# Four row strips for the spread of a gathered token's row, and three shared sum banks, in a decoder layer

## The chip, the cores and the metric

One core of a Trainium2 chip runs the whole layer in one launch. The metric is the device time of that launch in microseconds; before the change it is 2251.37 us, the median of 3 runs (2251.34 to 2253.24).

## The reference, cut to what matters

288 tokens (256 prompt, 32 sample) pass a mixer and then a retrieval of single-neuron experts. The second part is the one that the change touches:

```python
def blk(tb):                                   # tokens x 2048
    q = (tb @ wq).reshape(TOK_BLOCK, 8, 2, 128)
    s = einsum('thpd,hpkd->thpk', q, keys)
    ...                                        # top 16 of each half, then top 16 of the sums, for 8 heads
    eid = i1 * 128 + i2                        # 128 experts of 16384 per token
    g = softmax(fv)
    hid = gelu(einsum('td,ted->te', tb, u_tab[eid]))
    return einsum('te,ted->td', g * hid, v_tab[eid])
```

`u_tab` and `v_tab` have 16384 rows of 2048 values.

## The kernel before

The first 208 tokens (ND) go through all experts as dense products: 16 groups of 8 x 128 experts, for each group 4 quads of U units (sums over 16 chunks of the model width, in `zb`) and 16 V units (in `vb`). Every weight is loaded as float32, split by ScalarE into a high part (`hi`) and by VectorE into the rest (`lo`), and multiplied as float32r in two products, of 416 and 208 columns; a unit is 8 such pairs. The last 80 tokens (NGT) are gathered: beside the dense units, GpSimd's indirect transfers fetch the 128 U rows of a token, one per partition, TensorE spreads the token's own row over 128 partitions (`spread_row`, 512 values at a time into bank `vb[3]`), and VectorE multiplies and sums (`dot`). The V rows of the token are gathered too and multiplied by its weights in `value_token`, four products on four strips of 32 output partitions. The functions `beside(n)` set after which dense unit each of these steps comes, on every engine in the same order; the spread of the next 512 values waits until the dot has read the bank. The four `zb` banks hold two pairs of U sums, the banks `vb[0]` and `vb[1]` the V sums, `vb[2]` the value sums.

Of the kernel before, what the change touches and what calls it, by code (L numbers as in the profile page):

```python
# [101 lines left out]
def chunk_unit(c):  # L102

    return 53 * c // 48 - 8
# [10 lines left out]
def chunks_at(n):  # L115

    return [c for c in range(4 * NGT) if chunk_unit(c) == n]
# [7 lines left out]
def batches_at(n, delay):  # L125

    return [i for i in range(NGT // 8) if chunk_unit(32 * i + 31) + delay == n]
ON_POOL = 2

# [26 lines left out]
def layer_kernel(nc, xT_d, cT_d, glu0_d, w_ada_d, w_in_d, w_out_d, w_q_d, keys_d, u_d, v_d, u_rows, v_rows, ck_d, cv_d,  # L156
# [118 lines left out]
    h_rows = [at(f"h_rows{b}", [ROWS, 2, 512], F32R, (x_at + 14336, peer + 67968)[b]) for b in range(2)]  # L275
    h_tail = at("h_tail", [P, 512], F32R, peer + 72064)
    twice = at("twice", [P, KC, 2, NT], F32, peer + 74112)
    pick = at("pick", [ROWS, NR], F32R, peer + 96768)
# [18 lines left out]
    hid_4 = at("hid_4", [P, 64], F32, rs_at)  # L297
# [8 lines left out]
    with ExitStack() as ctx:  # L306
# [123 lines left out]
        hid_kept = sem("hid_kept")  # L430
# [24 lines left out]
        def ahead_slot(u):  # L455

            if u >= 2 * AHEAD - 4:
                return 12 + u % 4
            return u if u < 4 else (8 if (u - 4) % 8 < 4 else 4) + u % 4

# [205 lines left out]
        def _(pool):  # L666
# [61 lines left out]
            for n in range(20, 32):  # L728
# [6 lines left out]
            pool.wait_ge(hs_turned, 1)  # L735
            pool.tensor_copy(twice[:, :, :, :], hF[:, :, ND + NR:T].unsqueeze(2).to_broadcast([P, KC, 2, NT])) \
                .then_inc(twice_ready, 1)
# [47 lines left out]
            for g in range(1, NG - 1):  # L785
                if 2 <= g < NG - 2:
                    pool.wait_ge(w_ready, PP * g + PP)
                    load_gates(g + 2)
                for n in range(32 * (g - 2), 32 * (g - 1)):
                    for c in chunks_at(n):  # L790
                        t = c // 4
                        if c % 4 == 3 and t + 2 < NGT:
                            pool.wait_ge(dots_done, c + 1)
                            gather(ug[t % 2], u_rows, t + 2, ug_in[t % 2])
                    for t in tokens_at(n):
                        if t + 2 < NGT:
                            pool.wait_ge(token_used, t + 1)
                            gather(vg[t % 2], v_rows, t + 2, vg_in[t % 2])
# [8 lines left out]
        def _(act):  # L807
# [281 lines left out]
            for j in range(KC // 2):  # L1089
                b = j % 2  # L1090
                if j == 2:
# [4 lines left out]
                    for r in (0, NR):  # L1096
                        last = act.activation(pick[r:r + NR, :], ident[r:r + NR, r:r + NR], ACT.Copy)
                    last.then_inc(hs_copied, 1)
# [83 lines left out]
            def gelu(p):  # L1182

                b = p % 2
                act.wait_ge(z_sum, p + 3)
                act.activation(gl[b][:, :, :], zs[b][:, :, :], ACT.Gelu).then_inc(gelu_done, 1)

            def weigh_hi(g, pp, par):

                b, out = pp % 2, w_first[par] if pp == 0 else w_rest[pp - 1]  # L1190
                act.wait_ge(z_sum, PP * (g - 2) + pp + 3)
# [8 lines left out]
            def beside(n):  # L1200

                for i in batches_at(n, 3):
                    act.wait_ge(hid_kept, i + 1)
# [71 lines left out]
            root(zb[:, 0, 0:T], D, stat_ready, 3)  # L1275
# [6 lines left out]
        def _(pe):  # L1282
# [333 lines left out]
            for k in range(KC):  # L1616
                for r in (0, NR):
                    last = pe.matmul(vb[r:r + NR, k // 4, P * (k % 4):P * (k % 4) + P], hF[:, k, ND:ND + NR], ident,
                                     start=True, stop=True)
            last.then_inc(hs_turned, 1)  # L1620

            def turn_tail():

                pe.wait_ge(twice_ready, 1)
                for k in range(KC):
                    j, kk = k // 4, k % 4
                    last = pe.matmul(vb[2 * NT * j:2 * NT * j + 2 * NT, 2, P * kk:P * kk + P],
                                     twice[:, k, :, :].rearrange("p s t -> p (s t)"), ident, start=True, stop=True)
                last.then_inc(hs_turned, 1)
# [4 lines left out]
            turn_tail()  # L1634
# [59 lines left out]

            def u_quad(q, p, pp, n=None, ahead_banks=False):

                for s in range(4):
                    bank = 2 * (pp % 2) + s // 2
                    if s % 2 == 0:
                        pe.wait_ge(z_sum, p + 1)  # L1700
                        if ahead_banks:
                            pe.wait_ge(ahead_gelu, AHEAD - 1 + s // 2)
                    pe.wait_ge(lo_ready, 4 * q + s + 5)
                    for j in range(8):
                        k = 8 * (s % 2) + j
                        w_h, w_l = hi[s][:, j * P:(j + 1) * P], lo[4 * (q % 2) + s][:, j * P:(j + 1) * P]
                        if k == KC - 1:
                            pe.matmul(zb[:, bank, 0:ND], w_l, act_hl[:, k, 0, 0:ND], start=False, stop=False)
                        last = pe.matmul(zb[:, bank, 0:2 * ND], w_h, act_hl[:, k, :, 0:ND], start=(k == 0), stop=(k == KC - 1))  # L1709
                        if k < KC - 1:  # L1710
                            last = pe.matmul(zb[:, bank, 0:ND], w_l, act_hl[:, k, 0, 0:ND], start=False, stop=False)  # L1711
# [4 lines left out]
            def v_blocks(q, c, par, bank, e0, e1):  # L1716

                s = c % 4
                for e in range(e0, e1):
                    v_h, v_l = hi[s][:, P * e:P * e + P], lo[4 * (q % 2) + s][:, P * e:P * e + P]  # L1720
                    w = w_first[par] if e < 2 else w_rest[e // 2 - 1]
                    if e == GI - 1:
                        pe.matmul(vb[:, bank, 0:ND], v_l, w[:, e % 2, 0, :], start=False, stop=False)  # L1723
                    last = pe.matmul(vb[:, bank, 0:2 * ND], v_h, w[:, e % 2, :, :], start=(e == 0), stop=(e == GI - 1))  # L1724
                    if e < GI - 1:
                        last = pe.matmul(vb[:, bank, 0:ND], v_l, w[:, e % 2, 0, :], start=False, stop=False)  # L1726
                return last

            def v_unit(q, g, c, par):

                pe.wait_ge(vb_free, KC * g + c + 1)
                pe.wait_ge(lo_ready, 4 * q + c % 4 + 5)
                v_blocks(q, c, par, c % 2, 0, GI).then_inc(unit_used, 1)

            def spread_row(c):

                if c == 0:
                    pe.wait_ge(hs_copied, 3)
                else:
                    pe.wait_ge(dots_done, c)  # L1740
                t, j = c // 4, c % 4
                if t < NR:
                    one, rows = pick[:, t:t + 1], h_rows[j // 2][:, j % 2, :]
                else:
                    if c == 4 * NR:
                        pe.wait_ge(hs_split, 3)
                    one, rows = pick_tail[:, j, t - NR:t - NR + 1], h_tail[:, :]
                pe.matmul(vb[:, 3, :], one.to_broadcast([P, P]), rows, start=True, stop=True).then_inc(spread, 1)  # L1748
# [20 lines left out]
            def beside(n):  # L1769

                for c in chunks_at(n):
                    spread_row(c)
# [32 lines left out]
            for c in range(4):  # L1805
                pe.wait_ge(vb_free, KC * (NG - 1) + min(c, 1) + 1)
                pe.wait_ge(lo_ready, 4 * q + c + 5)
                v_blocks(q, c, 1, c, 0, GI - 2)
            pe.wait_ge(w_ready, PP * NG)
            for c in range(4):  # L1810
                v_blocks(q, c, 1, c, GI - 2, GI).then_inc(unit_used, 1)
            for c in range(4, KC):
                pe.wait_ge(vb_free, KC * (NG - 1) + c - 1)
                pe.wait_ge(lo_ready, 4 * (q + c // 4) + c % 4 + 5)
                v_blocks(q + c // 4, c, 1, c % 4, 0, GI).then_inc(unit_used, 1)

            for k in range(2):
                pe.wait_ge(sq_added, KC // 2 + k)
                pe.matmul(zb[:, 0, 0:T], ones, sq[:, 4 * k, :], start=(k == 0), stop=False)
            for k in range(8, KC):  # L1820
                if k % 4 == 0:
                    pe.wait_ge(sq_ready, KC // 2 + 2 + k // 4)
                last = pe.matmul(zb[:, 0, 0:T], ones, sq[:, k, :], start=False, stop=(k == KC - 1))
# [3 lines left out]
        def _(dve):  # L1827
# [65 lines left out]
            dve.sem_inc(z_sum, 2)  # L1893
# [306 lines left out]
            for j in range(KC // 2):  # L2200
# [4 lines left out]
                if j == 2:  # L2205
                    for b2 in range(2):
                        dve.wait_ge(hs_copied, b2 + 1)
                        rest = h_rows[b2][NR:ROWS, :, :]
                        dve.tensor_tensor(rest, vb[NR:ROWS, 2 * b2:2 * b2 + 2, :], rest.bitcast(F32), ALU.subtract) \
                            .then_inc(hs_split, 1)  # L2210
# [4 lines left out]
                                           AX_X, ALU.max))  # L2215
                if j == 3:
                    settle()
                    dve.wait_ge(hs_copied, 4)
# [98 lines left out]
            def add_halves(q, p, pp):  # L2317

                b = pp % 2
                dve.wait_ge(unit_used, 4 * q + 8)  # L2320
                halves = zb[:, 2 * b:2 * b + 2, 0:2 * ND].rearrange("p e (h t) -> p e t h", h=2)
                dve.tensor_reduce(zs[b][:, :, :], halves, AX_X, ALU.add).then_inc(z_sum, 1)
# [26 lines left out]
            def dot(c):  # L2349

                t, j = c // 4, c % 4
                b = t % 2
                if j == 0:
                    dve.wait_ge(ug_in[b], 8 * (t - b) + 16)
                if c >= 64 and c % 32 == 0:
                    dve.wait_ge(hid_kept, c // 32 - 1)
                dve.wait_ge(spread, c + 1)
                u = ug[b][:, 512 * j:512 * j + 512]
                dve.tensor_tensor_reduce(u, u, vb[:, 3, :], 1.0, 0.0, ALU.mult, ALU.add, hid_4[:, c % 64:c % 64 + 1]) \  # L2359
                    .then_inc(dots_done, 1)  # L2360
# [28 lines left out]
            def beside(n):  # L2389

                for c in chunks_at(n):
                    dot(c)
                for i in batches_at(n, 0):
                    dve.wait_ge(dots_done, 32 * i + 32)
                    dve.tensor_reduce(hid_s[:, 8 * i:8 * i + 8],
                                      hid_4[:, 32 * (i % 2):32 * (i % 2) + 32].rearrange("p (t j) -> p t j", j=4),
                                      AX_X, ALU.add) \
                        .then_inc(hid_kept, 1)
# [17 lines left out]
            def u_quad(q, g, pp, par, gates_wait, n=None):  # L2416

                for s in range(4):
                    if s == 3:
                        add_halves(q, PP * (g - 2) + pp, pp)  # L2420
# [6 lines left out]
            def add_sums(q, g, c):  # L2427

                dve.wait_ge(unit_used, 4 * q + c % 4 + 5)
                sums = vb[:, c % 2, 0:2 * ND].rearrange("p (h t) -> p h t", h=2)  # L2430
# [189 lines left out]
```

## Time and profile before

| | before |
|---|---|
| profiled execution, its own time | 2247.8 us |
| its span | 2246.0 us |
| TensorE (PE) busy | 2175.7 us (97%), 14886 products |
| VectorE (DVE) busy | 1668.7 us (74%) |
| ScalarE (ACT) busy | 916.3 us (41%) |
| moved by DMA | 673.49 MB, mean 300 GB/s |
| mean granted clock | 0.994 |

The share of busy time is of the span; products overlap with the next one, and their ends are modelled. The spreads ran from 987.6 to 1998.9 us of the span, 320 of them. The chain that ended last lies 84% on TensorE and 7% on VectorE.

### The profile page before, as it was taken

To read this page: it belongs to the slowest core of one execution; us is meant where nothing else is said; L and a number is where in the kernel's file an instruction comes from. 1 tells how busy PE (TensorE), PEld (TensorE's weight loads), DVE (VectorE), ACT (ScalarE), POOL (GpSimd) and SP (SyncE) were. 2 spreads that over 40 slices of the span, in tenths; PEclk is the share of its full clock that TensorE was granted. 3 is DMA by queue.
4 is the path that set the end of the run, shared out by engine and by line. 5 is a ranking of instruction groups with operands and counts; after the bars stand their busy time and mean duration, and the time that the engine had idled before them with its cause. 6 is when DMAs were issued, how large, how long until landed. Compare 5 with 4: busy or idle time off the path is not lost.

```text
span 2246.0 us, 37321 instructions
## 1 busy us (share of the span) xinstructions
PE 2175.7 (97%) x14886; PEld 1927.0 (86%) x14886; DVE 1668.7 (74%) x3054; ACT 916.3 (41%) x1093; POOL 399.9 (18%) x337
## 2 busy tenths in 40 slices
PE   7899999899999999999999999999999999999996
PEld 1599888678799899999998888999888888989996
DVE  3269777654557899888878878787887877876686
ACT  1332323453443148444434434444343443444444
POOL 1044001300000046011122222222122221211000
PEclk9899999999999999999999999999999999999998
DMA  9957665798844465788899899999999999988763
GB/s 400 416 218 298 261 270 213 297 353 309 356 155 151 153 216 224 275 287 301 310 347 364 339 380 345 352 358 342 358 366 346 361 356 357 338 313 300 284 207 117
DMA packets 113334, 673.49 MB, mean 300 GB/s; under 512 B 12337, under 2 KB 13745, under 8 KB 50321
## 3 DMA queue, kind: packets, MB, share of 16 engines
q1 hardware_dynamic: 77184, 444.63, 52.6%
q0 software_dynamic: 33648, 219.49, 25.8%
q10 hardware_dynamic: 2336, 7.05, 0.8%
q8 instruction: 119, 1.95, 0.3%
q14 instruction: 47, 0.38, 0.0%
HBM read 649.17 MB, written 21.95 MB: 299 GB/s over the span
## 4 chain that ended last, share of the span: by engine, by line
PE 84%; DVE 7%; DMA 6%; ACT 1%; issue 1%; SPq 0%; POOL 0%; DVEq 0%; ACTq 0%
PE vb L1724 17%; PE zb L1709 15%; PE vb L1726 7%; PE zb L1711 7%; PE zb L550 6%; PE zb L552 5%; PE zb L551 5%; PE vb L1758 3%; PE vb L1748 3%; DMA ada_first<-in_w_ada 3%; PE vb L1308 2%; PE vb L1689 2%; PE zb L1665 1%; DVE lo L490 1%; PE vb L1555 1%; PE vb L1723 1%
## 5 line engine op out<-in xcount | busy, mean ns | idle before, releaser
L485 ACT ACTIVATE hi<-raw_two 128x1024 fp32r<-128x1024 f32 x624 | 657.1, 1058 | 966.3 <-PE vb L1724 308.4
L490 DVE TENSOR_TENSOR lo<-raw_two,hi 128x1024 fp32r<-128x1024 f32 x624 | 764.3, 1230 | 276.8 <-ACT hi L485 272.4
L1709 PE MATMUL zb<-act_hl,hi 128*128 128x416 f32 x1792 | 556.4, 368 | 0.0
L1724 PE MATMUL vb<-w_rest,hi 128*128 128x416 f32 x1536 | 495.3, 367 | 0.0
L1711 PE MATMUL zb<-act_hl,lo 128*128 128x208 f32 x1680 | 435.5, 259 | 0.0
L1709 PEld LDWEIGHTS zb<-act_hl,hi 128*128 128x128 f32 x1792 | 334.9, 188 | 35.9 <-issue 24.3
L1726 PE MATMUL vb<-w_rest,lo 128*128 128x208 f32 x1280 | 329.8, 258 | 0.0
L1711 PEld LDWEIGHTS zb<-act_hl,lo 128*128 128x128 f32 x1680 | 320.4, 191 | 5.2
L1724 PEld LDWEIGHTS vb<-w_rest,hi 128*128 128x128 f32 x1536 | 288.5, 188 | 1.4
L550 PE MATMUL zb<-act_hl,hi 128*128 128x288 f32 x960 | 287.8, 300 | 0.4 <-DVEq L1999 0.4
L551 PE MATMUL zb<-act_hl,hi 128*128 128x288 f32 x960 | 282.5, 294 | 0.0
L552 PE MATMUL zb<-act_hl,lo 128*128 128x288 f32 x960 | 282.1, 294 | 0.0
L2359 DVE CUSTOM_DVE_ANT_0 ug<-ug,vb 128x512 f32<-128x512 f32 x320 | 217.9, 681 | 36.7 <-PE vb L1748 35.0
L1726 PEld LDWEIGHTS vb<-w_rest,lo 128*128 128x128 f32 x1280 | 244.1, 191 | 0.0
L742 POOL DMA_INDIRECT ug<-in_u_rows,idx x80 | 128.2, 1603 | 568.3 <-DVE hid L2359 553.4
L550 PEld LDWEIGHTS zb<-act_hl,hi 128*128 128x128 f32 x960 | 180.0, 187 | 15.8 <-issue 15.1
L551 PEld LDWEIGHTS zb<-act_hl,hi 128*128 128x128 f32 x960 | 181.4, 189 | 0.1
L552 PEld LDWEIGHTS zb<-act_hl,lo 128*128 128x128 f32 x960 | 181.2, 189 | 0.0
L1724 PE MATMUL vb<-w_first,hi 128*128 128x416 f32 x512 | 171.3, 367 | 3.6 <-DVE x L2496 1.6
L2434 DVE TENSOR_TENSOR acc<-acc,vb 128x416 f32<-128x416 f32 x224 | 131.0, 585 | 52.5 <-PE vb L1724 49.4
L742 POOL DMA_INDIRECT vg<-in_v_rows,idx x80 | 105.7, 1321 | 276.5 <-PE vb L1758 254.7
L1726 PE MATMUL vb<-w_first,lo 128*128 128x208 f32 x512 | 131.8, 257 | 0.0
(301 smaller groups left out, 2721.5 us busy)
## 6 DMA issues: line engine op xcount, KB each, us to landing
raw_two<-in_v SPq DMA_DIRECT2D x128, 1024.0 KB, 7.1
raw_two<-in_u SPq DMA_DIRECT2D x112, 1024.0 KB, 6.4
raw_two<-in_w_in SPq DMA_DIRECT2D x40, 1024.0 KB, 9.6
ada_first<-in_w_ada SPq DMA_DIRECT2D x64, 512.0 KB, 8.7
ada_mid<-in_w_ada SPq DMA_DIRECT2D x64, 512.0 KB, 5.3
ada_late<-in_w_ada SPq DMA_DIRECT2D x64, 512.0 KB, 7.3
raw_two<-in_w_out SPq DMA_DIRECT2D x16, 1024.0 KB, 6.1
raw_two<-in_w_q SPq DMA_DIRECT2D x16, 1024.0 KB, 4.9
```

Of the source, the lines that this page charges most:

```text
L485: act.activation(hi[s][:, :], raw[4 * (q % 2) + s], ACT.Copy).then_inc(hi_ready, 1)
L490: dve.tensor_tensor(lo[4 * (q % 2) + s][:, :], raw[4 * (q % 2) + s], hi[s][:, :].bitcast(F32), ALU.subtract) \
L550: pe.matmul(zb[:, bank, 0:T], w_h, act_hi[:, k, :], start=(k == 0), stop=False)
L551: pe.matmul(zb[:, bank, 0:T], w_h, act_lo[:, k, :], start=False, stop=False)
L552: last = pe.matmul(zb[:, bank, 0:T], w_l, act_hi[:, k, :], start=False, stop=(k == KC - 1))
L742: pool.indirect_dma_start(out=dst[:, :], out_offset=None, in_=rows_d, in_offset=bass.IndirectOffsetOnAxis(ap=idx[:, t:t + 1], axis=0)) \
L1709: last = pe.matmul(zb[:, bank, 0:2 * ND], w_h, act_hl[:, k, :, 0:ND], start=(k == 0), stop=(k == KC - 1))
L1711: last = pe.matmul(zb[:, bank, 0:ND], w_l, act_hl[:, k, 0, 0:ND], start=False, stop=False)
L1724: last = pe.matmul(vb[:, bank, 0:2 * ND], v_h, w[:, e % 2, :, :], start=(e == 0), stop=(e == GI - 1))
L1726: last = pe.matmul(vb[:, bank, 0:ND], v_l, w[:, e % 2, 0, :], start=False, stop=False)
L2359: dve.tensor_tensor_reduce(u, u, vb[:, 3, :], 1.0, 0.0, ALU.mult, ALU.add, hid_4[:, c % 64:c % 64 + 1]) \
L2434: dve.tensor_tensor(acc[:, c, :, :], acc[:, c, :, :], sums, ALU.add).then_inc(vb_free, 1)
```

## The change

The rows of the 80 tokens are laid out anew: partition strip j (32 partitions) holds values 512 j to 512 j + 511 of 16 tokens, once as a high part and once as the rest, for five sets of 16 tokens (before, 64 tokens lay on 128 partitions with all 2048 values, and the last 16 as now). For that GpSimd doubles every set (`twice`), and TensorE turns it in 16 products a set. A token is spread by four products, each from the 32 partitions of one strip, into the four banks `zb[0]` to `zb[3]`; VectorE makes one dot of 2048 values per token instead of four of 512, straight into `hid_s`, so the additions of the four parts fall away. From the third pair on, the U sums leave `zb`: U and V sums take the banks `vb[3]`, `vb[0]`, `vb[1]` in turn (V sums from the third group on), each waiting for the reader of three banks before. A U sum is added from its own bank as soon as it is complete, so there are two additions per quad. The last V group uses the four `zb` banks.

```diff
-def chunk_unit(c):
-
-    return 53 * c // 48 - 8
+def spread_unit(t):
+
+    return 53 * (4 * t + 3) // 48 - 8
...
+SUM_BANKS = (3, 0, 1)
+
+
+def z_slot(p, e):
+
+    if p < PP:
+        return 2 * (p - 2) + e
+    return 4 + 24 * (p // PP - 1) + (e if p % PP == 0 else 16 + 2 * (p % PP) + e)
+
+
+def v_slot(g, c):
+
+    return 4 + 24 * (g - 2) + 2 + c
...
-    h_rows = [at(f"h_rows{b}", [ROWS, 2, 512], F32R, (x_at + 14336, peer + 67968)[b]) for b in range(2)]
+    h_rows = [at(f"h_rows{b}", [P, 2, 512], F32R, (x_at + 14336, peer + 67968)[b]) for b in range(2)]
     h_tail = at("h_tail", [P, 512], F32R, peer + 72064)
-    twice = at("twice", [P, KC, 2, NT], F32, peer + 74112)
-    pick = at("pick", [ROWS, NR], F32R, peer + 96768)
+    twice = [at(f"twice{i}", [P, KC, 2, NT], F32, zone + 45568 + 2048 * i if i < 4 else peer + 74112) for i in range(5)]
...
+        def z_bank(p, e):
+
+            return zb[:, 2 * p + e, :] if p < 2 else vb[:, SUM_BANKS[z_slot(p, e) % 3], :]
+
+        def v_bank(g, c):
+
+            return vb[:, c % 2, :] if g < 2 else vb[:, SUM_BANKS[v_slot(g, c) % 3], :]
...
-            pool.wait_ge(hs_turned, 1)
-            pool.tensor_copy(twice[:, :, :, :], hF[:, :, ND + NR:T].unsqueeze(2).to_broadcast([P, KC, 2, NT])) \
-                .then_inc(twice_ready, 1)
+            for i in range(5):
+                if i == 4:
+                    pool.wait_ge(hs_turned, 1)
+                tokens = hF[:, :, ND + NT * i:ND + NT * i + NT]
+                pool.tensor_copy(twice[i][:, :, :, :], tokens.unsqueeze(2).to_broadcast([P, KC, 2, NT])) \
+                    .then_inc(twice_ready, 1)
...
+            def turn_tokens(i, bank):
+
+                pe.wait_ge(twice_ready, i + 1)
+                for kk in range(4):
+                    for j in range(4):
+                        both = twice[i][:, 4 * j + kk, :, :].rearrange("p s t -> p (s t)")
+                        last = pe.matmul(vb[2 * NT * j:2 * NT * j + 2 * NT, bank, P * kk:P * kk + P], both, ident,
+                                         start=True, stop=True)
+                return last
+
+            for i in range(4):
+                last = turn_tokens(i, i)
             last.then_inc(hs_turned, 1)
-
...
+            def wait_bank(m):
+
+                if m in (1, 2):
+                    pe.wait_ge(vb_free, 2 + 2 * KC - 2 + m)
+                elif m >= 3:
+                    i, r = divmod(m - 3 - 4, 24)
+                    if m - 3 < 4:
+                        pe.wait_ge(z_sum, 4 + m - 3 + 1)
+                    elif 2 <= r < 2 + KC:
+                        pe.wait_ge(vb_free, 2 + KC * (i + 2) + r - 2 + 1)
+                    else:
+                        pe.wait_ge(z_sum, 8 + 8 * i + (r if r < 2 else r - KC) + 1)
+
             def u_quad(q, p, pp, n=None, ahead_banks=False):
 
                 for s in range(4):
-                    bank = 2 * (pp % 2) + s // 2
                     if s % 2 == 0:
-                        pe.wait_ge(z_sum, p + 1)
+                        out = z_bank(p, s // 2)
                         if ahead_banks:
                             pe.wait_ge(ahead_gelu, AHEAD - 1 + s // 2)
+                        elif p >= 2:
+                            wait_bank(z_slot(p, s // 2))
                     pe.wait_ge(lo_ready, 4 * q + s + 5)
                     for j in range(8):
                         k = 8 * (s % 2) + j
                         w_h, w_l = hi[s][:, j * P:(j + 1) * P], lo[4 * (q % 2) + s][:, j * P:(j + 1) * P]
                         if k == KC - 1:
-                            pe.matmul(zb[:, bank, 0:ND], w_l, act_hl[:, k, 0, 0:ND], start=False, stop=False)
-                        last = pe.matmul(zb[:, bank, 0:2 * ND], w_h, act_hl[:, k, :, 0:ND], start=(k == 0), stop=(k == KC - 1))
+                            pe.matmul(out[:, 0:ND], w_l, act_hl[:, k, 0, 0:ND], start=False, stop=False)
+                        last = pe.matmul(out[:, 0:2 * ND], w_h, act_hl[:, k, :, 0:ND], start=(k == 0), stop=(k == KC - 1))
                         if k < KC - 1:
-                            last = pe.matmul(zb[:, bank, 0:ND], w_l, act_hl[:, k, 0, 0:ND], start=False, stop=False)
+                            last = pe.matmul(out[:, 0:ND], w_l, act_hl[:, k, 0, 0:ND], start=False, stop=False)
                     last.then_inc(unit_used, 1)
                     if n is not None:
                         beside(n + s)
 
-            def v_blocks(q, c, par, bank, e0, e1):
+            def v_blocks(q, c, par, out, e0, e1):
 
                 s = c % 4
                 for e in range(e0, e1):
                     v_h, v_l = hi[s][:, P * e:P * e + P], lo[4 * (q % 2) + s][:, P * e:P * e + P]
                     w = w_first[par] if e < 2 else w_rest[e // 2 - 1]
                     if e == GI - 1:
-                        pe.matmul(vb[:, bank, 0:ND], v_l, w[:, e % 2, 0, :], start=False, stop=False)
-                    last = pe.matmul(vb[:, bank, 0:2 * ND], v_h, w[:, e % 2, :, :], start=(e == 0), stop=(e == GI - 1))
+                        pe.matmul(out[:, 0:ND], v_l, w[:, e % 2, 0, :], start=False, stop=False)
+                    last = pe.matmul(out[:, 0:2 * ND], v_h, w[:, e % 2, :, :], start=(e == 0), stop=(e == GI - 1))
                     if e < GI - 1:
-                        last = pe.matmul(vb[:, bank, 0:ND], v_l, w[:, e % 2, 0, :], start=False, stop=False)
+                        last = pe.matmul(out[:, 0:ND], v_l, w[:, e % 2, 0, :], start=False, stop=False)
                 return last
 
             def v_unit(q, g, c, par):
 
-                pe.wait_ge(vb_free, KC * g + c + 1)
+                if g < 2:
+                    pe.wait_ge(vb_free, KC * g + c + 1)
+                else:
+                    wait_bank(v_slot(g, c))
                 pe.wait_ge(lo_ready, 4 * q + c % 4 + 5)
-                v_blocks(q, c, par, c % 2, 0, GI).then_inc(unit_used, 1)
-
-            def spread_row(c):
-
-                if c == 0:
-                    pe.wait_ge(hs_copied, 3)
+                v_blocks(q, c, par, v_bank(g, c), 0, GI).then_inc(unit_used, 1)
+
+            def spread_token(t):
+
+                if t == 0:
+                    pe.wait_ge(hs_split, 3)
+                    pe.wait_ge(z_sum, 4)
                 else:
-                    pe.wait_ge(dots_done, c)
-                t, j = c // 4, c % 4
-                if t < NR:
-                    one, rows = pick[:, t:t + 1], h_rows[j // 2][:, j % 2, :]
-                else:
-                    if c == 4 * NR:
-                        pe.wait_ge(hs_split, 3)
-                    one, rows = pick_tail[:, j, t - NR:t - NR + 1], h_tail[:, :]
-                pe.matmul(vb[:, 3, :], one.to_broadcast([P, P]), rows, start=True, stop=True).then_inc(spread, 1)
+                    pe.wait_ge(dots_done, t)
+                i, tt = t // NT, t % NT
+                rows = h_rows[i // 2][:, i % 2, :] if i < 4 else h_tail[:, :]
+                for j in range(4):
+                    strip = slice(TS * j, TS * j + TS)
+                    last = pe.matmul(zb[:, j, :], pick_tail[strip, j, tt:tt + 1].to_broadcast([TS, P]), rows[strip, :],
+                                     start=True, stop=True)
+                last.then_inc(spread, 1)
...
                     sides = ident.rearrange("p (j s t) -> p s j t", j=4, s=2)
                     mark(dve.tensor_tensor(pick_tail[:, :, :], sides[:, 1], sides[:, 0], ALU.subtract))
                     settle()
                     mark(dve.tensor_reduce(lo_rows[:, :], pick_tail[:, :, :].bitcast(F32).rearrange("p j t -> p (j t)"),
                                            AX_X, ALU.max))
+                    settle()
+                    for b2 in range(2):
+                        dve.wait_ge(hs_copied, b2 + 1)
+                        rows = h_rows[b2][:, :, :]
+                        dve.scalar_tensor_tensor(rows, vb[:, 2 * b2:2 * b2 + 2, :], lo_rows[:, 0:1], rows.bitcast(F32),
+                                                 ALU.mult, ALU.subtract).then_inc(hs_split, 1)
                 if j == 3:
-                    settle()
-                    dve.wait_ge(hs_copied, 4)
+                    dve.wait_ge(hs_copied, 3)
                     dve.scalar_tensor_tensor(h_tail[:, :], vb[:, 2, :], lo_rows[:, 0:1], h_tail[:, :].bitcast(F32),
                                              ALU.mult, ALU.subtract).then_inc(hs_split, 1)
...
-            def add_halves(q, p, pp):
-
-                b = pp % 2
-                dve.wait_ge(unit_used, 4 * q + 8)
-                halves = zb[:, 2 * b:2 * b + 2, 0:2 * ND].rearrange("p e (h t) -> p e t h", h=2)
-                dve.tensor_reduce(zs[b][:, :, :], halves, AX_X, ALU.add).then_inc(z_sum, 1)
+            def add_halves(q, p, e):
+
+                dve.wait_ge(unit_used, 4 * q + 2 * e + 6)
+                halves = z_bank(p, e)[:, 0:2 * ND].rearrange("p (h t) -> p t h", h=2)
+                dve.tensor_reduce(zs[p % 2][:, e, :], halves, AX_X, ALU.add).then_inc(z_sum, 1)
...
-            def dot(c):
-
-                t, j = c // 4, c % 4
+            def dot(t):
+
                 b = t % 2
-                if j == 0:
-                    dve.wait_ge(ug_in[b], 8 * (t - b) + 16)
-                if c >= 64 and c % 32 == 0:
-                    dve.wait_ge(hid_kept, c // 32 - 1)
-                dve.wait_ge(spread, c + 1)
-                u = ug[b][:, 512 * j:512 * j + 512]
-                dve.tensor_tensor_reduce(u, u, vb[:, 3, :], 1.0, 0.0, ALU.mult, ALU.add, hid_4[:, c % 64:c % 64 + 1]) \
-                    .then_inc(dots_done, 1)
+                dve.wait_ge(ug_in[b], 8 * (t - b) + 16)
+                dve.wait_ge(spread, t + 1)
+                dve.tensor_tensor_reduce(ug[b][:, :], ug[b][:, :], zb[:, :, :].rearrange("p j x -> p (j x)"), 1.0, 0.0,
+                                         ALU.mult, ALU.add, hid_s[:, t:t + 1]).then_inc(dots_done, 1)
```

## Rows read from the trace of the kernel before

**Rows 1.** Timeline of TensorE, 1300 to 1309 us: start us, us, engine, line, work.

```profile
1300.38 0.39 PE L1748 MATMUL vb<-h_rows,pick 128*128 128x512 f32 x1
1300.61 0.35 PE L1724 MATMUL vb<-w_first,hi 128*128 128x416 f32 x1
...
1303.33 1.06 PE L1758 MATMUL vb<-vg,w_col 128*32 128x512 f32 x8
1304.33 0.46 PE L1724 MATMUL vb<-w_first,hi 128*128 128x416 f32 x1
```

**Rows 2.** Groups by line and shape, 1150 to 1900 us, as the page's part 5.

```profile
L2359 DVE CUSTOM_DVE_ANT_0 ug<-ug,vb 128x512 f32<-128x512 f32 x233 | 158.7, 681 | 31.3 <-PE vb L1748 29.7 <-DMA ug<-in_u_rows,idx 1.4
...
L1758 PE MATMUL vb<-vg,w_col 128*32 128x512 f32 x480 | 63.9, 605 | 0.0
...
L1724 PEld LDWEIGHTS vb<-w_first,hi 128*128 128x128 f32 x256 | 48.0, 188 | 25.4 <-DVE acc L2434 16.8 <-issue 8.4
```

**Rows 3.** Windows: stretch, length, TensorE busy (products), granted clock, DMA share, GB/s.

```profile
1300.00:1500.00 200.00, 198.60 (x1286) 1.00 0.95 359
...
1500.00:1700.00 200.00, 199.84 (x1299) 1.00 0.93 353
```

More of the change, by code:

```diff
@@ L112, with spreads_at @@
 LAST_QUADS = 32 * (NG - 3) - 12
-def chunks_at(n):
-    return [c for c in range(4 * NGT) if chunk_unit(c) == n]
+def spreads_at(n):
+    return [t for t in range(NGT) if spread_unit(t) == n]
 def tokens_at(n):
@@ L125, in batches_at @@
 def batches_at(n, delay):
-    return [i for i in range(NGT // 8) if chunk_unit(32 * i + 31) + delay == n]
+    return [i for i in range(NGT // 8) if spread_unit(8 * i + 7) + delay == n]
 ON_POOL = 2
+SUM_BANKS = (3, 0, 1)
[5 more added lines that the diff above has]
+    return 4 + 24 * (g - 2) + 2 + c
 ZB = TS + DS
@@ L296, in layer_kernel @@
     w_s = at("w_s", [P, NGT], F32, small_at + 768)
-    hid_4 = at("hid_4", [P, 64], F32, rs_at)
     w_col = [at(f"w_col{b}", [P, TS], F32, rs_at + 256 + 128 * b) for b in range(2)]
@@ L429, in layer_kernel @@
         dots_done = sem("dots_done")
-        hid_kept = sem("hid_kept")
         hid_gelu = sem("hid_gelu")
@@ L789, in _ @@
                 for n in range(32 * (g - 2), 32 * (g - 1)):
[L790 to L793, printed above, removed]
+                    for t in spreads_at(n):
+                        if t + 2 < NGT:
+                            pool.wait_ge(dots_done, t + 1)
                             gather(ug[t % 2], u_rows, t + 2, ug_in[t % 2])
@@ L1095, in _ @@
                         act.activation(h_rows[b2][:, :, :], vb[:, 2 * b2:2 * b2 + 2, :], ACT.Copy).then_inc(hs_copied, 1)
-                    for r in (0, NR):
-                        last = act.activation(pick[r:r + NR, :], ident[r:r + NR, r:r + NR], ACT.Copy)
-                    last.then_inc(hs_copied, 1)
                 if j == 3:
@@ L1184, in gelu @@
                 b = p % 2
-                act.wait_ge(z_sum, p + 3)
+                act.wait_ge(z_sum, 2 * p + 2)
                 act.activation(gl[b][:, :, :], zs[b][:, :, :], ACT.Gelu).then_inc(gelu_done, 1)
@@ L1190, in weigh_hi @@
                 b, out = pp % 2, w_first[par] if pp == 0 else w_rest[pp - 1]
-                act.wait_ge(z_sum, PP * (g - 2) + pp + 3)
+                act.wait_ge(z_sum, 2 * (PP * (g - 2) + pp) + 2)
                 act.activation(gl[b][:, :, :], zs[b][:, :, :], ACT.Gelu).then_inc(gelu_done, 1)
@@ L1202, in beside @@
                 for i in batches_at(n, 3):
-                    act.wait_ge(hid_kept, i + 1)
+                    act.wait_ge(dots_done, 8 * i + 8)
                     act.activation(hid_s[:, 8 * i:8 * i + 8], hid_s[:, 8 * i:8 * i + 8], ACT.Gelu).then_inc(hid_gelu, 1)
@@ L1274, in _ @@
                     quad_hi(Q_PEER + NK - 9)
-            root(zb[:, 0, 0:T], D, stat_ready, 3)
+            root(vb[:, 0, 0:T], D, stat_ready, 3)
             scaled(3)
@@ L1615, in _ @@
             pe.wait_ge(mods_ready, ADA_TILES + 2)
[L1616 to L1619, printed above, removed]
-            last.then_inc(hs_turned, 1)
[L1622 to L1629, printed above, removed]
+            def turn_tokens(i, bank):
[8 more added lines that the diff above has]
+                last = turn_tokens(i, i)
+            last.then_inc(hs_turned, 1)
             pe.wait_ge(keys_in, 16)
@@ L1633, in _ @@
             pe.wait_ge(hs_split, 2)
-            turn_tail()
+            turn_tokens(4, 2).then_inc(hs_turned, 1)
             key_scores(0)
@@ L1769, in beside @@
             def beside(n):
-                for c in chunks_at(n):
-                    spread_row(c)
+                for t in spreads_at(n):
+                    spread_token(t)
                 for t in tokens_at(n):
@@ L1805, in _ @@
             for c in range(4):
-                pe.wait_ge(vb_free, KC * (NG - 1) + min(c, 1) + 1)
+                pe.wait_ge(dots_done, NGT)
                 pe.wait_ge(lo_ready, 4 * q + c + 5)
-                v_blocks(q, c, 1, c, 0, GI - 2)
+                v_blocks(q, c, 1, zb[:, c, :], 0, GI - 2)
             pe.wait_ge(w_ready, PP * NG)
             for c in range(4):
-                v_blocks(q, c, 1, c, GI - 2, GI).then_inc(unit_used, 1)
+                v_blocks(q, c, 1, zb[:, c, :], GI - 2, GI).then_inc(unit_used, 1)
             for c in range(4, KC):
@@ L1814, in _ @@
                 pe.wait_ge(lo_ready, 4 * (q + c // 4) + c % 4 + 5)
-                v_blocks(q + c // 4, c, 1, c % 4, 0, GI).then_inc(unit_used, 1)
+                v_blocks(q + c // 4, c, 1, zb[:, c % 4, :], 0, GI).then_inc(unit_used, 1)
             for k in range(2):
                 pe.wait_ge(sq_added, KC // 2 + k)
-                pe.matmul(zb[:, 0, 0:T], ones, sq[:, 4 * k, :], start=(k == 0), stop=False)
+                pe.matmul(vb[:, 0, 0:T], ones, sq[:, 4 * k, :], start=(k == 0), stop=False)
             for k in range(8, KC):
@@ L1822, in _ @@
                     pe.wait_ge(sq_ready, KC // 2 + 2 + k // 4)
-                last = pe.matmul(zb[:, 0, 0:T], ones, sq[:, k, :], start=False, stop=(k == KC - 1))
+                last = pe.matmul(vb[:, 0, 0:T], ones, sq[:, k, :], start=False, stop=(k == KC - 1))
             last.then_inc(stat_ready, 1)
@@ L1892, in _ @@
             dve.sem_inc(vb_free, 2)
-            dve.sem_inc(z_sum, 2)
             dve.sem_inc(x1_tile, 1)
@@ L2205, in _ @@
                 if j == 2:
[L2206 to L2210, printed above, removed]
                     sides = ident.rearrange("p (j s t) -> p s j t", j=4, s=2)
@@ L2389, in beside @@
             def beside(n):
[L2391 to L2398, printed above, removed]
+                for t in spreads_at(n):
+                    dot(t)
                 for i in batches_at(n, 6):
@@ L2418, in u_quad @@
                 for s in range(4):
-                    if s == 3:
-                        add_halves(q, PP * (g - 2) + pp, pp)
+                    if s >= 2:
+                        add_halves(q, PP * (g - 2) + pp, s - 2)
                     if n is not None:
@@ L2429, in add_sums @@
                 dve.wait_ge(unit_used, 4 * q + c % 4 + 5)
-                sums = vb[:, c % 2, 0:2 * ND].rearrange("p (h t) -> p h t", h=2)
-                if isinstance(g, int) and g == 0:
+                sums = v_bank(g, c)[:, 0:2 * ND].rearrange("p (h t) -> p h t", h=2)
+                if g == 0:
                     dve.tensor_copy(acc[:, c, :, :], sums).then_inc(vb_free, 1)
@@ L2466, in _ @@
                     add_halves(Q_PEER, 0, 0)
+                    add_halves(Q_PEER, 0, 1)
             weigh(PP + 1, 1, 1, None)
@@ L2477, in _ @@
                 if c == 1:
+                    add_halves(Q_PEER + 5, 1, 0)
                     add_halves(Q_PEER + 5, 1, 1)
@@ L2495, in _ @@
                 for h in range(2):
-                    last = dve.scalar_tensor_tensor(x2[:, c, 0:ND], vb[:, c % 4, ND * h:ND * h + ND], m_g5[:, c, 0:1],
+                    last = dve.scalar_tensor_tensor(x2[:, c, 0:ND], zb[:, c % 4, ND * h:ND * h + ND], m_g5[:, c, 0:1],
                                                     x2[:, c, 0:ND], ALU.mult, ALU.add)
```

## The prediction

> The change acts from 987 to about 2,000 us, where TensorE is full: 198.60 us busy of 200 [rows 3], so the time there is the sum of its steps, as long as the transfers keep up.
>
> What it removes from that path is in the spreads. One spread of 512 columns holds TensorE for 1300.61 - 1300.38 = 0.23 us [rows 1], so the four of a token cost 0.92 us. There are as many products afterwards, but each uses 32 array rows and a bank of its own, so they may run side by side. The trace shows products on four column strips doing that: the eight records of the value products, 605 ns each on average [rows 2], fit between 1303.33 and 1304.33 [rows 1]. A set of four thus took 0.50 us. For row strips no row shows it; I take between 0.23 and 0.50 us per set, 0.37 in the middle. The saving is 80 x (0.92 - 0.37) = 44 us.
>
> A third bank for the V sums should also shorten the wait of the first weight load of a V unit for the sum's addition, 16.8 us in 750 [rows 2]. Most of that lies under running products; I count 5 us.
>
> Against it stands the transfer side. The DMA engines are already at 0.95 and 0.93 [rows 3]; 4.5% more speed brings them to 0.97 to 0.99, which leaves hardly any reserve. I take 6 us back for that. VectorE's 320 dots of 681 ns [rows 2] become 80 of, by an estimate, 2.2 to 2.7 us: no more work, but in lumps, which the weight parts made ahead of TensorE should cover. Net about 43 us.
>
> The strongest way to the other side: row strips run one after another, so nothing is saved, and each long dot delays weight parts or a sum bank so that TensorE waits 0.4 us per token: 80 x 0.4 = 32 us, 2,283 us.
>
> I predict 2,208 us, range 2,190 to 2,236; the chance of faster by over 0.2% is 0.87, within 0.2% 0.06, slower 0.07.

## The result and the profile after

With the change the kernel takes 2212.07 us (median of 4 runs, 2209.76 to 2214.89) against 2251.36 us before: a ratio of 0.9825, 95% interval 0.9809 to 0.9841, 39 us less. The profiled execution took 2209.76 us, with a span of 2208.0 us.

The gain lies where the spreads run. The fourth spread of the kernel before and the last one, and the first and the last set of the kernel after, stand at the same places of the dense work:

```profile
995.52 0.39 PE L1748 MATMUL vb<-h_rows,pick 128*128 128x512 f32 x1
...
1998.94 0.41 PE L1748 MATMUL vb<-h_tail,pick_tail 128*128 128x512 f32 x1
```

```profile
995.53 0.51 PE L1782 MATMUL zb<-h_rows,pick_tail 32*128 32x512 f32 x4
...
1963.04 0.50 PE L1782 MATMUL zb<-h_tail,pick_tail 32*128 32x512 f32 x4
```

Between them pass 1003.4 us before and 967.5 us after, 35.9 us less. What follows takes 2246.0 - 1998.9 = 247.1 us before and 2208.0 - 1963.0 = 245.0 us after.

The timeline of the kernel after shows one spread between two V units (start us, length us, engine, line; PEld is the load of weights, and in brackets stands the idle time before it):

```profile
1306.72 0.19 PEld L1757 LDWEIGHTS vb<-w_rest,hi 128*128 128x128 f32 x1
1306.82 0.37 PE L1757 MATMUL vb<-w_rest,hi 128*128 128x416 f32 x1
...
1307.11 0.19 PEld L1782 LDWEIGHTS zb<-h_rows,pick_tail 32*128 32x128 f32 x4 [0.20 <-issue]
1307.12 0.50 PE L1782 MATMUL zb<-h_rows,pick_tail 32*128 32x512 f32 x4
...
1307.55 0.19 PEld L1757 LDWEIGHTS vb<-w_first,hi 128*128 128x128 f32 x1 [0.24 <-issue]
1307.55 0.46 PE L1757 MATMUL vb<-w_first,hi 128*128 128x416 f32 x1
...
1307.84 0.26 PE L1759 MATMUL vb<-w_first,lo 128*128 128x208 f32 x1
```

Four products of 0.49 us each fit into one record of 0.50 us, so they do run side by side. But the step is not the price of one product. From the last product of the unit (1306.82) to the first of the next (1307.55) pass 0.73 us, where two products at a unit's end without a spread start 0.21 us apart (the median of the 184 such pairs from 950 to 2000 us), and the product after the set holds TensorE for 1307.84 - 1307.55 = 0.29 us instead of 0.19. The brackets show where it goes: the strips' weights are not loaded under the running product, nor are the next product's under the strips, while the first line shows a load beginning 0.10 us ahead of its product.

The groups by line of the kernel after, 1150 to 1900 us, answer to [rows 2]:

```profile
L2388 DVE CUSTOM_DVE_ANT_0 ug<-ug,zb 128x2048 f32<-128x2048 f32 x60 | 137.1, 2285 | 4.8 <-PE zb L1782 4.4
...
L1757 PEld LDWEIGHTS vb<-w_first,hi 128*128 128x128 f32 x256 | 48.3, 189 | 30.3 <-issue 21.9 <-DVE acc L2457 8.4
...
L1782 PE MATMUL zb<-h_rows,pick_tail 32*128 32x512 f32 x200 | 25.2, 492 | 0.0
```

A dot of 2048 values takes 2.29 us, and VectorE's wait for the spread falls from 29.7 to 4.4 us. Ahead of a V unit's first weights 8.4 us of idle time are put down to the addition of a sum instead of 16.8 us; what that is worth is told below.

The windows of the kernel after (stretch, length, TensorE busy and products, granted clock, DMA share, GB/s) answer to [rows 3]:

```profile
1300.00:1500.00 200.00, 200.00 (x1336) 1.00 0.96 371
1500.00:1700.00 200.00, 200.00 (x1340) 1.00 0.96 365
```

TensorE stays full, the DMA share rises by 0.01 and 0.03, and the granted clock is 1.00 (2.4 GHz) in these windows as it was before, so the clock has no part in the difference.

The waits of TensorE's loads from 950 to 2000 us (engine, line, what it waited for: us, times, longest), of the kernel before:

```profile
PEld vb L1724 <- DVE acc L2434: 21.0, 25, 0.8
PEld zb L1709 <- issue: 21.0, 25, 0.8
PEld vb L1758 <- issue: 20.1, 70, 0.3
PEld vb L1724 <- issue: 9.2, 11, 0.8
PEld vb L1748 <- DVE hid L2359: 7.6, 19, 1.1
PEld zb L1709 <- DVE zs L2322: 6.7, 8, 0.8
PEld zb L1709 <- DVE lo L490: 0.8, 1, 0.8
```

and of the kernel after:

```profile
PEld vb L1742 <- issue: 28.9, 55, 0.8
PEld vb L1757 <- issue: 27.7, 55, 0.8
PEld zb L1782 <- issue: 15.5, 80, 0.2
...
PEld vb L1757 <- DVE acc L2457: 10.9, 13, 0.8
PEld vb L1742 <- DVE lo L510: 6.7, 8, 0.8
PEld vb L1742 <- DVE acc L2457: 1.7, 2, 0.8
```

These waits have to be read by their lengths. In the timeline, the load that follows a set of value products stands idle 0.84 us in both kernels, and the view puts that down to whichever signal came last, or to none (`issue`). In the kernel before these are 25 + 25 + 11 + 8 + 1 = 70 waits, as many as there are sets of value products (L1758), and every wait for `acc` and for `zs` is one of them. So none of them is a wait for the addition of a sum, and their smaller number after the change says nothing of the third bank. In both kernels no product waits for an addition in this stretch.

The waits for the dot before (`hid`) are of another kind. They are 0.15 to 1.11 us long, they stand at 19 of the 320 spreads, and after the change there are none. Two kinds are new: about 0.20 us before each of the 80 sets, and 0.24 us behind the sets that no value products follow, which are counted in the two upper lines of the kernel after.

So two causes can share the 39 us: the strips, and the waits that fell away. The six experiments separate them. Each is an edit of the kernel after.

### The profile page after: what moved, and what is told of

It reads as the page before. It is cut to its first block, busy times and chain, and to the rows that moved or that the text cites. A ratio compares the mean times of both kernels' runs of the same rounds, so it can differ in the third digit from the quotient of the medians.

```text
span 2208.0 us, 37014 instructions
## 1 busy us (share of the span) xinstructions
PE 2146.2 (97%) x14950; PEld 1888.9 (86%) x14950; DVE 1648.4 (75%) x2620; ACT 911.8 (41%) x1091; POOL 404.4 (18%) x341
## 4 chain that ended last, share of the span: by engine, by line
PE 90%; DMA 5%; DVE 3%; ACT 1%; issue 1%; SPq 0%; POOL 0%; DVEq 0%; ACTq 0%
PE vb L1757 18%; PE vb L1742 16%; PE vb L1759 7%; PE vb L1744 7%; PE zb L570 6%; PE zb L572 5%; PE zb L571 5%; PE vb L1794 4%; PE zb L1684 3%; DMA ada_first<-in_w_ada 3%; PE vb L1708 2%; PE vb L1327 2%; PE zb L1782 2%; PE vb L1756 1%; PE vb L1574 1%; PE zb L1757 1%
## 5 line engine op out<-in xcount | busy, mean ns | idle before, releaser
L1742 PE MATMUL vb<-act_hl,hi 128*128 128x416 f32 x1728 | 530.7, 371 | 0.0
L1757 PE MATMUL vb<-w_rest,hi 128*128 128x416 f32 x1440 | 464.6, 367 | 0.0
L1744 PE MATMUL vb<-act_hl,lo 128*128 128x208 f32 x1620 | 419.7, 259 | 0.0
L1742 PEld LDWEIGHTS vb<-act_hl,hi 128*128 128x128 f32 x1728 | 320.1, 188 | 42.0 <-issue 32.2
L1759 PE MATMUL vb<-w_rest,lo 128*128 128x208 f32 x1200 | 309.8, 258 | 0.0
L1744 PEld LDWEIGHTS vb<-act_hl,lo 128*128 128x128 f32 x1620 | 309.1, 191 | 0.2
L570 PEld LDWEIGHTS zb<-act_hl,hi 128*128 128x128 f32 x960 | 180.0, 187 | 15.9 <-issue 15.2
L2388 DVE CUSTOM_DVE_ANT_0 ug<-ug,zb 128x2048 f32<-128x2048 f32 x80 | 182.8, 2286 | 6.2 <-PE zb L1782 5.5
L571 PEld LDWEIGHTS zb<-act_hl,hi 128*128 128x128 f32 x960 | 181.4, 189 | 0.1
L572 PEld LDWEIGHTS zb<-act_hl,lo 128*128 128x128 f32 x960 | 181.2, 189 | 0.0
L1757 PEld LDWEIGHTS vb<-w_first,hi 128*128 128x128 f32 x480 | 90.6, 189 | 41.5 <-issue 28.5
```

The costliest lines, as they stand in the source:

```text
L570: pe.matmul(zb[:, bank, 0:T], w_h, act_hi[:, k, :], start=(k == 0), stop=False)
L571: pe.matmul(zb[:, bank, 0:T], w_h, act_lo[:, k, :], start=False, stop=False)
L572: last = pe.matmul(zb[:, bank, 0:T], w_l, act_hi[:, k, :], start=False, stop=(k == KC - 1))
L1742: last = pe.matmul(out[:, 0:2 * ND], w_h, act_hl[:, k, :, 0:ND], start=(k == 0), stop=(k == KC - 1))
L1744: last = pe.matmul(out[:, 0:ND], w_l, act_hl[:, k, 0, 0:ND], start=False, stop=False)
L1757: last = pe.matmul(out[:, 0:2 * ND], v_h, w[:, e % 2, :, :], start=(e == 0), stop=(e == GI - 1))
```

## Experiments

### The four products on all 128 rows

```diff
                 for j in range(4):
-                    strip = slice(TS * j, TS * j + TS)
-                    last = pe.matmul(zb[:, j, :], pick_tail[strip, j, tt:tt + 1].to_broadcast([TS, P]), rows[strip, :],
+                    last = pe.matmul(zb[:, j, :], pick_tail[:, j, tt:tt + 1].to_broadcast([P, P]), rows,
                                      start=True, stop=True)
```

> Everything of the change stays, only the four products of a token use all 128 array rows instead of one strip of 32 each (the selecting column is zero outside its strip, so the sums are the same). My theory: two thirds of the gain come from the side-by-side strips and one third from waits that fell away (sum banks, one handshake per token). In the two traces a spread cost 0.225 us before, 0.90 per token; a set of strips costs 0.52 us and 0.11 more on the product behind it, 0.63, or 0.43 where the value products follow at once. So this run should lose 80 x 0.90 - (61 x 0.63 + 19 x 0.43) = 26 us: 2236 to 2240 us. Rival one, the strips are the whole gain: about 2250 us. Rival two, the gain comes from the sum banks and the single dot, not from strips: it stays at 2210 to 2214 us.

Measured: 2237.82 us (2235.69 to 2240.17), a ratio of 0.9939 (0.9923 to 0.9956) to the kernel before. Its timeline of TensorE, with value products behind the spread:

```profile
1300.96 0.37 PE L1757 MATMUL vb<-w_rest,hi 128*128 128x416 f32 x1
1301.17 1.08 PE L1781 MATMUL zb<-h_rows,pick_tail 128*128 128x512 f32 x4
1302.18 1.06 PE L1793 MATMUL vb<-vg,w_col 128*32 128x512 f32 x8
```

The same four products now need a record of 1.08 us in place of 0.50. Both rivals fall: the strips alone are worth 2237.82 - 2212.07 = 26 us, and the 13 us to the kernel before come from elsewhere. Where most of them lie is read from its first and last set:

```profile
996.02 1.08 PE L1781 MATMUL zb<-h_rows,pick_tail 128*128 128x512 f32 x4
...
1991.48 1.11 PE L1781 MATMUL zb<-h_tail,pick_tail 128*128 128x512 f32 x4
```

These are 995.5 us, 7.9 us less than in the kernel before. No spread waits for a dot here, and the loads of the kernel before had waited 7.6 us for dots. The part behind the last set takes 245.3 us instead of 247.1. The other 3 us can't be seen in the traces: the profiled execution of the kernel before, 2247.8 us, was itself 3.6 us under its median.

### One strip product in place of four

```diff
-                for j in range(4):
+                for j in range(4 if t == 0 else 1):
```

> Only the first of the four strip products of each token is issued (all four for the first token alone), so the dot reads three quarters of old data: three quarters of the spread are left out. My theory: the four products truly run at the same time, and what a set costs is one product and the change between whole-array and strip products before and behind it. Then leaving three out saves at most 0.05 us per token, 4 us: 2207 to 2212 us. Rival: the four run mostly one after another and are only cheaper each; then three quarters of some 47 us go, some 25 to 35 us: 2177 to 2187 us.

Measured: 2207.33 us (2204.39 to 2211.33), 5 us under the kernel after. Its timeline of TensorE:

```profile
1302.30 0.37 PE L1757 MATMUL vb<-w_rest,hi 128*128 128x416 f32 x1
1302.60 0.50 PE L1782 MATMUL zb<-h_rows,pick_tail 32*128 32x512 f32 x1
1303.03 0.46 PE L1757 MATMUL vb<-w_first,hi 128*128 128x416 f32 x1
```

One product costs the same step, 1303.03 - 1302.30 = 0.73 us. Over all such places the medians are 0.715 us with one product and 0.730 with four: three more strips cost 0.015 us. The four really run at once, and what is left of the spread's price is one product and the way into the strips and out of them. Three products fewer account for only about 1 of the 5 us: from the first set to the last pass 966.2 us instead of 967.5, and the first set began 4 us earlier, ahead of all that the edit touches.

### All four products on the same strip

```diff
-                    strip = slice(TS * j, TS * j + TS)
-                    last = pe.matmul(zb[:, j, :], pick_tail[strip, j, tt:tt + 1].to_broadcast([TS, P]), rows[strip, :],
+                    last = pe.matmul(zb[:, j, :], pick_tail[0:TS, 0, tt:tt + 1].to_broadcast([TS, P]), rows[0:TS, :],
```

> All four products of a token take the first strip of 32 rows (the four banks and the sizes stay; strip 0's values stand in for the other three), the rest is the change as it is. My theory: products of one strip can't run side by side, so three more products of 0.225 us each stand on TensorE's path per token: 80 x 3 x 0.225 = 54 us more, less the some 5 us that the three side-by-side products cost: about 2258 to 2268 us, slower than before the change. Rival: what makes the set cheap is the 32 rows of each product or the four banks, not four different strips: it stays at 2209 to 2216 us.

Measured: 2265.71 us (2264.96 to 2266.86), slower than before the change (ratio 1.0071, 1.0050 to 1.0092). Its timeline of TensorE:

```profile
1309.54 0.37 PE L1757 MATMUL vb<-w_rest,hi 128*128 128x416 f32 x1
1309.84 1.19 PE L1781 MATMUL zb<-h_rows,pick_tail 32*128 32x512 f32 x4
1310.95 1.06 PE L1793 MATMUL vb<-vg,w_col 128*32 128x512 f32 x8
```

The set grows from 0.50 to 1.19 us with the same sizes and the same four banks: the gain hangs on four different strips. The step from the product before the set to the one behind it is 1.41 us, 0.70 more than with one strip product: each of the three further products costs 0.23 us, as much as one on the whole array. So what makes this kernel slower than the one with whole-array products lies at the two edges of the set, where the shape changes.

### Two sum banks in place of three

```diff
-                elif m >= 3:
-                    i, r = divmod(m - 3 - 4, 24)
+                for k in (m - 3, m - 2):
+                    ...
+                    i, r = divmod(k - 4, 24)
...
```

> The spread stays on strips; only each U or V sum also waits for the reader of two banks before it, so that the three shared banks serve as two, as the V sums had before. My theory: the third bank is worth about the 10 us by which the waits of the weight loads for the sum additions became shorter (21.0 to 10.9 us): 2218 to 2226 us. Rival, the third bank is worth nothing and the strips are the whole gain: 2209 to 2215 us.

Measured: 2219.04 us (2217.87 to 2219.68), 7 us over the kernel after. Its waits, 950 to 2000 us, of the loads and of the products:

```profile
PEld vb L1759 <- DVE acc L2459: 19.1, 20, 1.8
...
PE vb L1759 <- DVE acc L2459: 4.7, 4, 1.5
PE vb L1759 <- issue: 1.6, 2, 0.9
```

Of the loads' 20 waits 16 are again the 0.84 us behind value products. What is new are the products: ahead of the first product of a V unit TensorE stands idle six times, 6.3 us in all, where in the kernel after it never does, and the part behind the last set grows from 245.0 to 247.3 us. So where U and V sums share their banks, the third bank is worth about 7 us. Those are not 7 of the 39 us: the kernel before kept its U sums in the four `zb` banks, its V sums had two banks to themselves, and its products did not wait for an addition in this stretch either. The time fell into the expected range, but the 10 us that it was worked out from were no waits for additions.

### Both together

The edits of the first and the fourth experiment in one kernel.

> Both edits together: the four products of a token on all 128 array rows, and every shared sum bank waits for the reader of two banks before. What is left of the change is the single dot per token with its one handshake, and the new layout. My theory: the parts add up, strips 26 us and third bank 7 us, so 2212 + 26 + 7 = 2245 us (2242 to 2248), and the last 6 us to the 2251 us of before are the single dot. Rival: the single dot is worth nothing, and without strips and third bank the kernel is back at 2250 to 2252 us.

Measured: 2245.17 us (2240.08 to 2247.56, 10 runs), a ratio of 0.9974 (0.9962 to 0.9986) to the kernel before. The two edits add up, 2212 + 26 + 7 = 2245 us, and some 5 us (3 to 9 by the interval) remain to the kernel before. They are not the worth of the one dot and handshake per token alone: two banks for U and V sums together are tighter than what the kernel before had, and here products of V units wait 1.5 us from 950 to 2000 us, which they did not before. So the 5 us are what dot and handshake bring, less what the tighter banks cost. The dot was not put back alone.

### No spread at all

```diff
+                if t:
+                    pe.sem_inc(spread, 1)
+                    return
                 for j in range(4):
```

> The spread products are left out altogether (but for the first token), all waits and signals, the dots and the gathers stay. It prices what the set still costs, and shows whether the transfers, whose engines were busy 0.95 to 0.96 of 1150 to 1900 us, leave room for more speed. My theory: TensorE alone sets the time, the set costs 61 x 0.63 + 19 x 0.43 = 47 us, so 2163 to 2169 us. Rival, the transfers are the next limit close by and took part of the gain back: the time falls by 20 us or less, to 2190 us or more, with waits for loaded weight tiles on the path.

Measured: 2171.45 us (2167.99 to 2174.79), 41 us under the kernel after, where 47 were expected. Its windows and, below, its waits from 950 to 2000 us:

```profile
1300.00:1500.00 200.00, 198.99 (x1331) 1.00 0.98 382
1500.00:1700.00 200.00, 197.53 (x1310) 0.99 0.97 377
```

```profile
ACT hi L505 <- DMA raw_two<-in_v: 161.1, 60, 5.0
...
ACT hi L505 <- DMA raw_two<-in_u: 127.7, 49, 4.8
...
PE vb L1797 <- DMA vg<-in_v_rows,idx: 3.7, 2, 2.5
```

The rival (20 us or less) falls: at a DMA share of 0.96 the transfers left room for most of another 47 us. They are near the end of it: ScalarE waits 289 us for weight tiles instead of 177, and TensorE's products wait 5.0 us, 3.7 of them for gathered V rows, where in the kernel after they never wait. The 6 us short of the forecast fit that, but no run shows them alone.

## Why the prediction was right, and which of its terms were off

The prediction said 2208 us, in 2190 to 2236, as the strips' saving plus a little from the sum banks, less something for the transfers. The kernel takes 2212 us, 39 us less than before, and the direction and the main cause were right. The main cause is that a token's row is spread by four products that run at the same time on four strips of 32 array rows. With the four products put back on all 128 rows, and nothing else, the kernel took 2237.8 us, so the strips bring 26 of the 39 us. With all four on the same strip it took 2265.7 us.

**The strips' saving, put at 44 us, was 26.** The step that failed is the price of such a set of four products, taken as 0.37 us in the middle of 0.23 to 0.50, after the value products (those of the gathered V rows, on four strips of 32 array columns), which took 0.50 us a set. The trace after shows 0.73 - 0.21 = 0.52 us more at the end of a unit of dense products, and 0.29 instead of 0.19 us for the product behind it: 0.63 us (by the unrounded times), or 0.43 where the value products follow at once. That is 61 x 0.63 + 19 x 0.43 = 47 us, where four whole-array products of 0.23 us took about 73. The missed part is not the overlap, which is all but complete: with one strip product in place of four, the step was 0.715 us instead of 0.730. It is the change of shape. Weight loads that normally lie under the product before had 0.20 us of idle time in front of the strips and 0.24 us behind them. The prediction had read the inside of a set and not its edges. The trace before had such edges at the value products, here with the spread ahead of them and the second product behind:

```profile
1303.01 0.40 PE L1748 MATMUL vb<-h_rows,pick 128*128 128x512 f32 x1
...
1304.62 0.26 PE L1726 MATMUL vb<-w_first,lo 128*128 128x208 f32 x1
```

The value products between them begin at 1303.33 us and the first product behind them at 1304.33, so the spread held TensorE for 0.32 us instead of 0.23, and the product behind for 0.29 instead of 0.19.

The Trainium skill, "TensorE: Matmul & The Clock Gate", section "Measured speedup vs the span model", gives 3.07 times for four row strips of 512 columns and about 4 ns for each tile beyond the first. The 0.015 us for three more strips agree with the second figure. As for the first, in this kernel the set gains 0.92 / 0.63 = 1.5 times at a unit's end, where a single set stands between whole-array products.

**The waits for the dots, put at nothing, are most of the other 13 us.** The prediction weighed the single dot only as a risk: long dots that delay VectorE's weight parts. But before the change the spread of the next 512 values had to wait until VectorE's dot had read the bank, and in that trace the loads of 19 of the 320 spreads stood idle for it, 7.6 us in all. With one dot of 2.29 us per token in place of four of 0.68, and one handshake, no spread waits. With whole-array products put back, but the single dot kept, the stretch with the spreads was still 7.9 us shorter than before, 995.5 against 1003.4 us. The dot was not put back alone. The risk did not come: after the change no product of TensorE waited for anything from 950 to 2000 us.

**The sum banks, put at 5 us, brought about 2.** The prediction started from 16.8 us that the loads of a V unit's first weights waited for the addition of a sum. That step was misread: each of these waits is 0.84 us long and stands behind a set of value products, as long as those that no signal ended, so it is an edge of the value products and no wait for a bank. No product waited for an addition while the spreads ran, before or after. Behind the last spread one wait of 1.5 us for a V sum fell away, and that part takes 245.0 us instead of 247.1. The third bank is needed all the same, since the U sums had to leave the four banks into which a token's row is now spread: with two shared banks instead of three, the kernel took 2219.0 us, and TensorE stood idle 6.3 us for sums.

**The 6 us taken back for the transfers were not seen.** At 0.95 and 0.96 of the DMA engines' time the kernel still followed TensorE: with the spread products left out it fell by another 41 us, to 2171.5, at a share of 0.97 and 0.98. A high share alone was not yet a limit: ScalarE's waits for weight tiles rose from 95 to 177 us with the change, and no product waited. Only without the spreads, where they were 289 us, did products wait, 3.7 us, for gathered rows.

The errors went both ways: 18 us too much for the strips, 14 too little for banks, dot and transfers together (-1 forecast, 13 measured). That they cancelled to a forecast 4 us from the result was luck. Putting the strips back showed 26 and 13 us; the traces give some 8 of the 13 to the dots and 2 to the part behind the last spread, and leave about 3 open.

## What to carry to other kernels

Where the data of a product fill few array rows, lay them out over four strips and let each strip write a bank of its own: the second to fourth product are nearly free. Price such a set by the start of the product before it to the start of the second one after it, since the loads that otherwise hide stand open at both edges. A set that stands beside other products on strips pays for an edge less (0.43 instead of 0.63 us here). And before a wait is counted as a saving, compare its length with the same wait where nothing was waited for: equal lengths, as the 0.84 us here, belong to the place and not to the signal that the profile names.

## What the runs showed of the hardware that was not expected

- Between products on the whole array the next weights are loaded under the running product. At a change between whole-array and strip products they are not: 0.20 us idle before the strips' load, 0.24 us before the next whole-array load, and 0.10 us more on the product behind. Behind a set of value products, on column strips, the next whole-array load stood idle 0.84 us every time, whichever signal the profile named.
- A single 32-row product between whole-array products costs 0.715 - 0.208 = 0.51 us at the unit's end, more than twice a whole-array one (0.23 us), though both run 512 columns. Three more on the same strip cost 0.23 us each, three more on other strips 0.005 us each.
- Four products on the same strip took a record of 1.19 us, on four strips 0.50 us, on the whole array 1.08 us.
- The 16 DMA engines carried 382 GB/s at a share of 0.98 with TensorE still 99% busy.
